# The first chunk's queries and keys are read from PSUM without copies, and PSUM banks are chosen by the place of their last reader

## The chip, the cores and the metric

One Trainium2 chip, all 8 of its cores; each core computes one element of the batch, and no core talks to another. The metric is the device time in microseconds of the slowest core, the median of several runs. A core has TensorE (matrix products, PE in the rows, PEld its weight loads), VectorE (DVE), ScalarE (ACT), GpSimd (POOL) and SyncE (SP, here used for its DMA queue). Products land in PSUM, eight banks of 128 x 512 words; everything else lies in one SBUF array that the rows call arena.

## The reference, cut to what matters

```python
mod = c_act @ w_ada + b_ada                       # six vectors of 1024
h   = rmsnorm(x, norm1_g) * (1 + sc1) + sh1
q, k, v, fg, xin, bg, cg = split(h @ w_in)
q = rmsnorm(q per head of 64, q_norm_g);  k = rmsnorm(k per head, k_norm_g)
logf = log_sigmoid(fg + b_forget);  F = cumsum(logf)
attn = softmax(q.k/8 + F[t] - F[s], causal) @ v   # 8 heads
conv = bg * causal_dwconv3(cg * xin)
x  = x + g1 * (concat(attn, conv) @ w_out)
h2 = rmsnorm(x, norm2_g) * (1 + sc2) + sh2
u  = causal_dwconv3(h2 @ w_up)                    # 2 x 2816 channels
x  = x + g2 * ((silu(u_gate) * u_val) @ w_down)
```

x is 2048 tokens by 1024 for each core. What the change touches is the line with q and k: each is divided, head by head, by the root of its mean square, and q is scaled by the two norm weights and by 1/8.

## The kernel before, in words

The 2048 tokens are 16 tiles of 128, in four chunks of four tiles (512 tokens). One Python list, SEQ, sets the order of everything. `build_sequence` walks TensorE's units in a written order (`tensor_order`), adds up planner costs, and puts each unit of the other engines at a planned time behind the product it reads; the list is sorted by that time, and each engine's program walks it and takes the units that are its own. So every engine works strictly in the order of this list, and semaphores say when a unit may start.

The units of this text, with their lines in the kernel before:

- ns, xn (lines 673 to 678 on ScalarE, 811 on VectorE): mean square and normalisation of one x tile, which SyncE's queue has loaded (line 1129; the next load of a buffer is issued when xn has read it). nb (557): its eight transposes on TensorE. ev (832): eight VectorE operations that scale and shift them into HT, the left side of all projections.
- v, fg, qk, cx, cc, cb (533): projections, eight products of 128 x 512 each, issued as two halves of four. fg is the forget gate. qk 4 to 7 are the keys and qk 0 to 3 the queries, two heads each. cx, cc, cb are the three inputs of the convolution, for four channel groups j.
- fe (695, 697), f1, f2, f3 (844 to 867): logarithm of the forget gate on ScalarE and its running sum on VectorE.
- For each qk: qc (874) copies the bank to SBUF on VectorE; sq (704) squares the copy on ScalarE; fin (568) is one product that sums the squares by head; rl (712, 714) makes 1/root of it, RS, by Ln and Exp on ScalarE; then km (1041) multiplies copy and RS on GpSimd, two half-width operations, into the keys KPAD, or qm (885, 890) does it on VectorE for the queries QPAD, two multiplications and two small copies. Copies, squares and RS have two buffers each, so unit k waits until unit k - 2 has been read.
- For each conv group: xs (721) copies cx on ScalarE; cz (900 to 903) multiplies it with cc on VectorE; ct (911 to 917) is the three-tap convolution; bs (728) copies cb; cm (1050) multiplies on GpSimd. There is one buffer of each, so xs of group j + 1 waits for cm of group j.
- s, ex, p, el, em (598/602, 736, 615, 748/750, 948): scores, exponential, product with v, and division for attention. mod (576) and g1, g2 (584): the rest of the modulation vectors. oa, o: output projection. u, sc, st, si, gt, ya, yb, y (632, 765, 966/969, 769, 983/1103, 649): the ConvFFN.

The stages: modulation and weight loads (0 to 46 us), chunk 0's projections (to 121 us) in the order v 0 to 3, fg, qk 4 to 7 with fin one unit late, four times cx cc cb, qk 0 to 3 with fin one unit late; then the projections of chunks 1 to 3, each interleaved with the attention of the chunk before; then the last attention with output projections; then, from 494 us, the ConvFFN.

PSUM banks are given out ahead of time by `_take` while the list is walked: each TensorE unit gets, of the banks allowed in its phase, the one whose last user was allocated longest ago; it must wait for the semaphores of that bank's last readers. In the first phase all eight banks are open to projections; from the first score unit on, banks 0 to 3 belong to scores (in pairs), 4 and 5 to p, 6 and 7 to the rest.

## Time and profile before

| what | us |
|---|---|
| median of 3 runs | 982.5 (980.69 to 983.4) |
| the profiled execution's own time | 982.84 |
| its span on the slowest core, core 5 | 981.3 (all cores: 976.1 to 981.3) |
| TensorE busy in products | 873.4 (89%) |
| VectorE busy | 579.5 (59%) |
| ScalarE busy | 465.1 (47%) |
| GpSimd busy | 192.1 (20%) |

All rows are of core 5 unless they say otherwise. The times are microseconds from the span's start. A row of the timeline gives start, length, engine, line, operation, output and inputs with shapes, count, and in square brackets how long the engine was idle before it and what ended that. A product's own length includes its way through the array, so eight products in a row show by their starts, not by their lengths, how fast they go.

### The profile page before, as it was taken

To read this page: it belongs to the slowest core of one execution; us is meant where nothing else is said; L and a number is where in the kernel's file an instruction comes from. 1 tells how busy PE (TensorE), PEld (TensorE's weight loads), DVE (VectorE), ACT (ScalarE), POOL (GpSimd) and SP (SyncE) were. 2 spreads that over 40 slices of the span, in tenths; PEclk is the share of its full clock that TensorE was granted. 3 is DMA by queue.
4 is the path that set the end of the run, shared out by engine and by line. 5 is a ranking of instruction groups with operands and counts; after the bars stand their busy time and mean duration, and the time that the engine had idled before them with its cause. 6 is when DMAs were issued, how large, how long until landed. Compare 5 with 4: busy or idle time off the path is not lost.

```text
span 981.3 us, 15231 instructions; the slowest of 8 cores (976.1 to 981.3 us)
## 1 busy us (share of the span) xinstructions
PE 873.4 (89%) x4640; PEld 410.7 (42%) x4640; DVE 579.5 (59%) x886; ACT 465.1 (47%) x686; POOL 192.1 (20%) x226
## 2 busy tenths in 40 slices
PE   1268788798989897989999999999999999999998
PEld 1124344344434343434444444444444444444443
DVE  4546765664564344435456888884665778778422
ACT  2324565578667776778733444543202444434000
POOL 3005123105102621000002333230001332331000
PEclk9989999899999999999999999999999999999999
DMA  8996154343101211823448877662634435331232
GB/s 163 186 202 138 45 97 83 90 83 49 33 23 47 71 45 44 203 99 126 137 137 208 147 122 135 111 106 46 212 108 110 84 65 85 65 65 22 76 139 86
DMA packets 29311, 100.38 MB, mean 102 GB/s; under 512 B 3248, under 2 KB 4528, under 8 KB 28848
## 3 DMA queue, kind: packets, MB, share of 16 engines
q0 software_dynamic: 13968, 47.73, 29.7%
q1 hardware_dynamic: 15264, 51.67, 15.7%
q8 instruction: 41, 0.67, 0.3%
q14 instruction: 38, 0.31, 0.1%
HBM read 129.29 MB, written 16.78 MB: 149 GB/s over the span
## 4 chain that ended last, share of the span: by engine, by line
PE 66%; DVE 10%; issue 8%; DMA 7%; ACT 6%; POOL 2%; ACTq 0%; DVEq 0%; POOLq 0%; SPq 0%
PE ps L632 23%; PE ps L533 16%; PE ps L649 14%; PE ps L598 5%; PE ps L615 5%; DMA arena<-w_v 4%; DVE arena L966 3%; DMA arena<-x 2%; DVE arena L969 2%; ACT arena L736 1%; DVE arena L832 1%; DVE arena L874 1%; ACT arena L673 1%; PE ps L557 1%; ACT arena L712 1%
## 5 line engine op out<-in xcount | busy, mean ns | idle before, releaser
L632 PE MATMUL ps<-arena 128*128 128x512 bf16 x1408 | 305.8, 379 | 2.5 <-DVE arena L969 2.5
L533 PE MATMUL ps<-arena 128*128 128x512 bf16 x1056 | 270.3, 392 | 30.8 <-DVE arena L874 14.8
L632 PEld LDWEIGHTS ps<-arena 128*128 128x128 bf16 x1408 | 137.4, 98 | 169.2 <-issue 4.6
L533 PEld LDWEIGHTS ps<-arena 128*128 128x128 bf16 x1056 | 101.3, 100 | 156.3 <-issue 57.3
L736 ACT ACTIVATE arena<-ps 128x1024 bf16<-128x1024 f32 (+2 forms) x160 | 140.7, 894 | 51.2 <-PE ps L602 28.4
L649 PE MATMUL ps<-arena 128*128 128x512 bf16 x704 | 153.6, 379 | 0.9 <-DVE arena L969 0.9
L966 DVE SCALAR_TENSOR_TENSOR arena<-ps,arena 128x1023 f32<-128x1023 f32 x88 | 112.5, 1279 | 61.1 <-POOL arena L1078 32.6
L765 ACT ACTIVATE arena<-ps,arena 128x1024 f32<-128x1024 f32 x88 | 96.1, 1106 | 53.6 <-PE ps L632 53.6
L969 DVE SCALAR_TENSOR_TENSOR arena<-ps,arena 128x1022 f32<-128x1022 f32 x88 | 112.7, 1281 | 9.5 <-DVE arena L966 0.5
L649 PEld LDWEIGHTS ps<-arena 128*128 128x128 bf16 x704 | 68.5, 98 | 82.3 <-issue 1.3
L598 PE MATMUL ps<-arena 128*128 128x512 bf16 (+1 forms) x320 | 89.6, 352 | 9.0 <-ACT arena L736 8.4
L615 PE MATMUL ps<-arena 128*128 128x512 bf16 (+1 forms) x320 | 85.2, 349 | 0.0
L769 ACT ACTIVATE arena<-arena 128x1024 f32<-128x1024 f32 x44 | 46.5, 1058 | 75.2 <-DVE arena L969 74.6
L832 DVE TENSOR_SCALAR arena<-ps,arena 128x128 bf16<-128x128 bf16 x240 | 63.0, 334 | 11.1 <-PE ps L557 10.9
L1007 POOL DMA_DIRECT2D arena<-w_up x44 | 25.0, 569 | 214.2 <-PE ps L632 192.3
L673 ACT ACTIVATE arena<-arena 128x1024 bf16<-128x1024 f32 x32 | 33.7, 1053 | 67.4 <-DMA arena<-x 34.5
L996 DVE TENSOR_TENSOR arena<-ps,arena 128x512 f32<-128x512 f32 x32 | 22.1, 689 | 69.6 <-PE ps L649 69.5
L1103 POOL TENSOR_TENSOR arena<-arena 128x1024 bf16<-128x1024 f32 x20 | 47.0, 2351 | 78.0 <-DVE arena L969 78.0
L1041 POOL TENSOR_TENSOR arena<-arena 64x512 bf16<-64x512 f32 x32 | 40.4, 1263 | 67.6 <-ACT arena L714 64.4
L764 ACT ACTIVATE arena<-ps 128x2 f32<-128x2 f32 x44 | 7.6, 172 | 92.3 <-PE ps L632 92.3
L598 PEld LDWEIGHTS ps<-arena 128*128 128x128 bf16 x320 | 30.1, 99 | 40.2 <-issue 15.1
L956 DVE TENSOR_TENSOR arena<-ps,arena 128x512 f32<-128x512 f32 x32 | 21.6, 686 | 38.5 <-PE ps L533 35.5
(85 smaller groups left out, 660.6 us busy)
## 6 DMA issues: line engine op xcount, KB each, us to landing
arena<-w_up POOLq DMA_DIRECT2D x44, 512.0 KB, 5.6
arena<-x SPq DMA_DIRECT2D x32, 512.0 KB, 4.6
arena<-w_ada POOLq DMA_DIRECT2D x24, 512.0 KB, 7.5
arena<-x1d SPq DMA_DIRECT2D x24, 512.0 KB, 4.3
x1d<-arena SPq DMA_DIRECT2D x16, 512.0 KB, 2.8
out<-arena SPq DMA_DIRECT2D x16, 512.0 KB, 2.9
arena<-w_down POOLq DMA_DIRECT2D x22, 256.0 KB, 7.1
arena<-w_out SPq DMA_DIRECT2D x8, 512.0 KB, 4.0
```

What stands on the lines that cost most here:

```text
L533: ins = pe.matmul(bank(BANK[u]), lhs, rhs, start=kc == 0, stop=kc == 7)
L598: ins = pe.matmul(P[:, off:off + n], KPAD[:, h, kb * 128:(kb + 1) * 128], QPAD[:, h, q0:512], start=True, stop=kind == "f")
L615: ins = pe.matmul(A[:, q0:512], VT[kb][:, h // 2, c0:c0 + 128], PT[i % 3][:, off:off + n], start=kb == 4 * tc, stop=i in GROUP_END and kb ...
L632: ins = pe.matmul(P[:, t2 * 512:(t2 + 1) * 512], UPAN[idx % 3][:, kc, gv * 128:(gv + 1) * 128], H2T[kc][:, hf * 1024 + t2 * 512:hf * 1024 ...
L649: ins = pe.matmul(bank(BANK["y", hf, g]), GT[j][:, t8 * 128:(t8 + 1) * 128], WDN[:, j, nh * 512:(nh + 1) * 512], start=j == 0, stop=j == N ...
L736: act.activation(out=PT[i % 3][:, 0:width], in_=bank(BANK["s", i], 2)[:, 0:width], func=AF.Exp).then_inc(s["a_p"], 1)
L765: act.activation(out=AC[n % 4], in_=P, func=AF.Copy, scale=pk["fcw"][:, 3 * cc + 2:3 * cc + 3]).then_inc(s["a_sc"], 1)
L769: act.activation(out=AC[(2 * idx) % 4], in_=AC[(2 * idx) % 4], func=AF.Silu).then_inc(s["a_silu"], 1)
L832: dve.tensor_scalar(out=dst, in0=P[:, c * 128:(c + 1) * 128], scalar1=a[:, c:c + 1], scalar2=b, op0=ALU.mult, op1=ALU.add).then_inc(s["v_e ...
L966: dve.scalar_tensor_tensor(out=ac[:, 1:1024], in0=P[:, 0:1023], scalar=pk["fcw"][:, 3 * cc + 1:3 * cc + 2], in1=ac[:, 1:1024], op0=ALU.mul ...
L969: dve.scalar_tensor_tensor(out=ac[:, 2:1024], in0=P[:, 0:1022], scalar=pk["fcw"][:, 3 * cc:3 * cc + 1], in1=ac[:, 2:1024], op0=ALU.mult, o ...
L1103: pool.tensor_tensor(out=GT[j], in0=AC[(2 * idx) % 4], in1=AC[(2 * idx + 1) % 4], op=ALU.mult).then_inc(s["p_gt"], 1)
```

## The change

What it does, in four parts.

1. In chunk 0 (tc = 0) the eight qc copies are gone. sq reads the bank of qk directly (ScalarE, waits for pe_qk), qm reads it directly too, and the keys' multiplication moves from GpSimd (km) to VectorE, as a new unit kd with the new semaphore v_k: two half-width operations that read the bank and RS. The bank of a qk unit is therefore released by qm or kd, not by qc. Chunks 1 to 3 keep qc, sq, km and qm as they were; their semaphore values are smaller by 8.
2. The planned time of sq in chunk 0 is 0.1 us behind its product, not 0.9. By the list, the order of TensorE's units is unchanged in the whole kernel, and so is every engine's order but for the units of chunk 0 that go or are replaced, and for sq, which now stands earlier among ScalarE's units. ScalarE's order there was fe, sq 4, rl 4, sq 5, rl 5, ns 6, sq 6, rl 6, sq 7, xs 0, rl 7 and becomes fe, sq 4, sq 5, rl 4, sq 6, rl 5, ns 6, sq 7, rl 6, xs 0, rl 7. Ahead of attention it was bs 3, sq 0, rl 0, ns 8, sq 1, rl 1, sq 2, rl 2 and becomes bs 3, sq 0, sq 1, rl 0, ns 8, sq 2, rl 1, sq 3, rl 2, ex 0, rl 3. VectorE's order becomes f1, f2, kd 4, ev 5, f3, kd 5, xn 6, kd 6, kd 7, cz 0, ct 0, cz 1, ..., and later ev 7, qm 0, xn 8, qm 1, qm 2, vc 4 (the copy of v 4), qm 3.
3. `_take` now picks the bank whose last reader stands earliest in SEQ. That rotates many banks in the rest of the kernel. The waits that differ in more than the bank's number or the semaphore's count lie in chunk 0, at the first score units, and around the start of the ConvFFN. At the passage to attention: v 4 now waits for the Ln of rl 1 (before: for the copy of query unit 0); score unit 0 waits for the Ln of rl 2 and for ev 7 (before: rl 1 and the copy of unit 2); fin 3 waits for the multiplications of qm 2, since it takes the bank of qk 2 (before: an old rl); mod 0 waits for the copy vc 4 (before: ev 7); score units 1 and 2 take the same bank pair as unit 0 and wait for ex 0 and ex 1. In the ConvFFN u 5 waits for st 3 (before: the residual of o 14) and u 12 for the copies of g2 (before: st 9).
4. The phases of the bank rules are written anew; the sets of banks allowed come out as before, but that the two-bank rule begins at v 4, a unit ahead of the first score unit. qk 0 to 3 of chunk 0 may not take banks 0 and 1. SyncE's last wait on p_k falls from 32 to 24, and POOL's first km waits for the weight copy as k == 9.

```diff
--- before.py
+++ after.py
...
@@ -220,11 +220,12 @@
             put(now + 4.5, ("f2",) + key)
             put(now + 7.0, ("f3",) + key)
         elif u[0] == "qk":
-            put(now + 0.1, ("qc",) + key)
-            put(now + 0.9, ("sq",) + key)
+            if u[1]:
+                put(now + 0.1, ("qc",) + key)
+            put(now + (0.9 if u[1] else 0.1), ("sq",) + key)
         elif u[0] == "fin":
             put(now + 0.1, ("rl",) + key)
-            put(now + 1.5, ("km" if u[2] >= 4 else "qm",) + key)
+            put(now + 1.5, ("qm" if u[2] < 4 else "km" if u[1] else "kd",) + key)
         elif u[0] == "cx":
             put(now + 0.1, ("xs",) + key)
         elif u[0] == "cc":
@@ -290,7 +291,7 @@
 
     tc, k = divmod(n - 1, 8)
     if k < 4:
-        return "p_k", 8 * tc + 2 * (k + 1)
+        return ("p_k", 8 * (tc - 1) + 2 * (k + 1)) if tc else ("v_k", 2 * (k + 1))
     return "v_q", 16 * tc + 4 * (k - 4) + 2
 
 
@@ -299,8 +300,24 @@
 FREED = {}
 _used = {b: (-1, []) for b in range(8)}
 
+READER = {"me": "mm", "v": "vc", "fg": "fe", "fin": "rl", "cx": "xs", "cc": "cz", "cb": "bs", "mod": "md", "s": "ex", "oa": "ra", "o": "rb",
+          "u": "st", "ya": "ye", "y": "ye"}
+
+
+def read_at(key):
+
+    kind = key[0]
+    if kind in READER:
+        return AT[(READER[kind],) + key[1:]]
+    if kind == "A":
+        return AT["em", key[1]]
+    if kind in ("g1", "g2"):
+        return AT["gb", key[1] + (0 if kind == "g1" else 2)]
+    return min(AT[(k,) + key[1:]] for k in ("ev", "ea", "cp", "qc", "kd", "qm") if (k,) + key[1:] in AT)
+
 
 def _take(key, choices, readers):
+
     b = min(choices, key=lambda c: max(_used[x][0] for x in c))
     BANK[key] = b[0]
     waits = {}
@@ -309,7 +326,7 @@
             waits[sem] = max(waits.get(sem, 0), val)
     FREED[key] = sorted(waits.items())
     for x in b:
-        _used[x] = (len(BANK), readers)
+        _used[x] = (read_at(key), readers)
 
 
 _one = lambda *bs: [(b,) for b in bs]
@@ -320,22 +337,28 @@
     if _u[0] == "h":
         _u = _u[1]
     _k = N[_u]
-    if _u[0] in ("s", "u") and _phase < {"s": 1, "u": 2}[_u[0]]:
-        _phase = {"s": 1, "u": 2}[_u[0]]
-    _misc = _one(6, 7) if _phase == 1 else _one(*range(8))
+
+    if _u[0] == "s":
+        _phase = 1 if ITEMS[_u[1]][0] < 2 else 2
+    if _u[0] == "v" and _u[1] >= 4:
+        _phase = 1 if _u[1] < 12 else 2
+    if _u[0] == "u":
+        _phase = 3
+    _misc = [_one(*range(8)), _one(6, 7), _one(6, 7), _one(*range(8))][_phase]
     if _u[0] == "me":
         _take(_u, _one(4, 5, 6, 7), [("v_me", _k)])
     elif _u[0] == "nb":
         if _u[1] < 4:
             _take(_u, _one(0, 1, 2, 3), [("a_ev", 4 * (_u[1] + 1))] if _u[1] % 2 else [("v_ev", n_ev(_u[1]))])
         else:
-            _take(_u, _one(6, 7) if _phase else _misc, [("v_ev", n_ev(_u[1]))])
+            _take(_u, _one(6, 7) if _phase == 3 else _misc, [("v_ev", n_ev(_u[1]))])
     elif _u[0] == "v":
         _take(_u, _misc, [("v_v", _k)])
     elif _u[0] == "fg":
         _take(_u, _misc, [("a_e", _k)])
     elif _u[0] == "qk":
-        _take(_u, _misc, [("v_qc", _k)])
+
+        _take(_u, _misc if _u[1] or _u[2] >= 4 else _one(*range(2, 8)), [("v_qc", _k - 8)] if _u[1] else [fin_read(_k)])
     elif _u[0] == "fin":
         _take(_u, _misc, [("a_rln", _k)])
     elif _u[0] == "cx":
@@ -353,7 +376,7 @@
     elif _u[0] == "p" and (_u[1] == 0 or GROUP_OF[_u[1]] != GROUP_OF[_u[1] - 1]):
         _take(("A", GROUP_OF[_u[1]]), _one(4, 5), [("v_norm", GROUP_OF[_u[1]] + 1)])
     elif _u[0] in ("oa", "o"):
-        _take(_u, _one(6, 7) if _phase == 1 else _one(4, 5, 6, 7), [("v_res", 2 * _u[1] + (1 if _u[0] == "oa" else 2))])
+        _take(_u, _one(6, 7) if _phase == 2 else _one(4, 5, 6, 7), [("v_res", 2 * _u[1] + (1 if _u[0] == "oa" else 2))])
     elif _u[0] == "u":
         _n = _u[1]
         _take(_u, [(0, 1), (2, 3)] if _n < 4 else [(0, 1), (2, 3), (4, 5), (6, 7)], [("v_stt", 2 * _n + 2)])
@@ -589,7 +612,9 @@
                     if u[1] == 0:
                         pe.wait_ge(s["v_oh"], 17)
                     if h == 0 and kind == "m":
-                        pe.wait_ge(s["p_k"], 8 * (tc + 1))
+                        pe.wait_ge(s["v_k"], 8)
+                        if tc:
+                            pe.wait_ge(s["p_k"], 8 * tc)
                         pe.wait_ge(s["d_kf%d" % tc], 32)
                     pe.wait_ge(s["v_q"], 16 * tc + 4 * (h // 2 + 1))
                     freed(u)
@@ -697,11 +722,15 @@
                     act.activation(out=FE, in_=FE, func=AF.Ln, bias=ONE1, scale=1.0).then_inc(s["a_l"], 1)
                 elif u[0] == "sq":
                     k = N[u]
-                    act.wait_ge(s["v_qc"], k)
                     if k > 2:
                         act.wait_ge(s["pe_ss"], k - 2)
                         act.wait_ge(s["a_sq"], k - 2)
-                    act.activation(out=SQ[k % 2], in_=QC[k % 2], func=AF.Square).then_inc(s["a_sq"], 1)
+                    if u[1]:
+                        act.wait_ge(s["v_qc"], k - 8)
+                        act.activation(out=SQ[k % 2], in_=QC[k % 2], func=AF.Square).then_inc(s["a_sq"], 1)
+                    else:
+                        act.wait_ge(s["pe_qk"], k)
+                        act.activation(out=SQ[k % 2], in_=bank(BANK[("qk",) + u[1:]]), func=AF.Square).then_inc(s["a_sq"], 1)
                 elif u[0] == "rl":
                     k = N[u]
                     act.wait_ge(s["pe_ss"], k)
@@ -866,9 +895,9 @@
                         dve.wait_ge(s["v_q"], 16 * tc)
                     dve.scalar_tensor_tensor(out=FT, in0=HI, scalar=pk["c2"], in1=FE, op0=ALU.mult, op1=ALU.add).then_inc(s["v_f"], 1)
                 elif u[0] == "qc":
-                    k = N[u]
+                    k = N[u] + 8
                     dve.wait_ge(s["pe_qk"], k)
-                    if k > 2:
+                    if k > 10:
                         sem, val = fin_read(k - 2)
                         dve.wait_ge(s[sem], val)
                     dve.tensor_copy(out=QC[k % 2], in_=bank(BANK[("qk",) + u[1:]])).then_inc(s["v_qc"], 1)
@@ -876,18 +905,27 @@
                     _, tc, n = u
                     k = N["rl", tc, n]
                     dve.wait_ge(s["a_rs"], k)
-                    dve.wait_ge(s["v_qc"], k)
+                    src = QC[k % 2] if tc else bank(BANK["qk", tc, n])
                     if tc:
+                        dve.wait_ge(s["v_qc"], k - 8)
 
                         dve.wait_ge(s["pe_s"], LAST_SCORE[tc - 1, n] + 1)
                     for h in (2 * n, 2 * n + 1):
                         rows, z = halves(h)
-                        dve.scalar_tensor_tensor(out=QPAD[rows, h, :], in0=QC[k % 2][rows, :], scalar=GQK[rows, :],
+                        dve.scalar_tensor_tensor(out=QPAD[rows, h, :], in0=src[rows, :], scalar=GQK[rows, :],
                                                  in1=RS[k % 2][rows, :], op0=ALU.mult, op1=ALU.mult).then_inc(s["v_q"], 1)
                     for h in (2 * n, 2 * n + 1):
                         rows, z = halves(h)
                         dve.wait_ge(s["v_f"], 6 * (tc + 1))
                         dve.tensor_copy(out=QPAD[z:z + 32, h, :], in_=FT[z:z + 32, :]).then_inc(s["v_q"], 1)
+                elif u[0] == "kd":
+                    _, tc, n = u
+                    k = N["rl", tc, n]
+                    dve.wait_ge(s["a_rs"], k)
+                    for h in (2 * (n - 4), 2 * (n - 4) + 1):
+                        rows, z = halves(h)
+                        dve.tensor_tensor(out=KPAD[rows, h, 0:512], in0=bank(BANK["qk", tc, n])[rows, :], in1=RS[k % 2][rows, :],
+                                          op=ALU.mult).then_inc(s["v_k"], 1)
                 elif u[0] == "cz":
                     _, tc, j = u
                     k = N[u]
@@ -1027,8 +1065,8 @@
                     _, tc, n = u
                     k = N["rl", tc, n]
                     pool.wait_ge(s["a_rs"], k)
-                    pool.wait_ge(s["v_qc"], k)
-                    if k == 1:
+                    pool.wait_ge(s["v_qc"], k - 8)
+                    if k == 9:
                         pool.wait_ge(s["p_wfg"], 1)
                     for h in (2 * (n - 4), 2 * (n - 4) + 1):
                         rows, z = halves(h)
@@ -1046,7 +1084,8 @@
                     pool.wait_ge(s["v_conv"], 3 * N[u])
                     if tc == 3 and j == 0:
                         pool.wait_ge(s["pe_md"], 16)
-                    pool.wait_ge(s["p_k"], 2 * before(u, "km"))
+                    if before(u, "km"):
+                        pool.wait_ge(s["p_k"], 2 * before(u, "km"))
                     pool.tensor_tensor(out=CONV[tc][:, j, :], in0=XS, in1=AV, op=ALU.mult).then_inc(s["p_cv"], 1)
                 elif u[0] == "fold":
                     kc = u[1]
@@ -1147,7 +1186,7 @@
                         sp.wait_ge(s["pe_qk"], 32)
                     else:
                         sp.wait_ge(s["v_q"], 64)
-                        sp.wait_ge(s["p_k"], 32)
+                        sp.wait_ge(s["p_k"], 24)
                     for t in (2 * u[1], 2 * u[1] + 1):
                         sp.dma_start(out=X5[t], in_=Dm["x"][rows(t), :]).then_inc(s["d_x5%d" % t], 16)
                 elif u[0] == "rb":
```

## Rows read from the trace of the kernel before

**Rows 1.** Windows: busy us (counts) of PE, PEld, DVE, ACT, POOL; clock, DMA, GB/s

```profile
71.30:74.50 3.20, 3.20 (x9) 1.19 (x10) 0.68 (x2) 1.84 (x3) 0.88 (x1) 0.53 0.97 198
...
120.00:494.00 374.00, 332.48 (x1973) 161.05 (x1971) 190.14 (x398) 260.66 (x386) 71.97 (x61) 0.97 0.33 82
494.00:981.30 487.30, 475.92 (x2255) 217.56 (x2253) 322.74 (x347) 160.66 (x213) 94.59 (x131) 1.00 0.48 106
```

**Rows 2.** Timeline of TensorE from the first fin (L568) to the second score

```profile
71.26 0.58 PE L568 MATMUL ps<-arena 128*128 128x512 bf16 x1 [3.10 <-ACT arena L704]
71.64 3.22 PE L533 MATMUL ps<-arena 128*128 128x512 bf16 x8
...
79.18 0.38 PE L568 MATMUL ps<-arena 128*128 128x512 bf16 x1 [1.93 <-ACT arena L704]
...
82.29 0.38 PE L568 MATMUL ps<-arena 128*128 128x512 bf16 x1 [0.99 <-ACT arena L704]
...
91.58 13.97 PE L533 MATMUL ps<-arena 128*128 128x512 bf16 x64
108.64 0.59 PE L568 MATMUL ps<-arena 128*128 128x512 bf16 x1 [3.09 <-ACT arena L704]
...
113.44 0.38 PE L568 MATMUL ps<-arena 128*128 128x512 bf16 x1 [0.69 <-ACT arena L704]
...
120.60 0.27 PE L598 MATMUL ps<-arena 128*128 128x256 bf16 x1 [0.22 <-DVE arena L890]
```

**Rows 3.** Groups by line and shape, 60 to 125 us: count, busy us, mean ns, idle

```profile
L1041 POOL TENSOR_TENSOR arena<-arena 64x512 bf16<-64x512 f32 x8 | 10.1, 1264 | 28.6 <-ACT arena L714 26.3 <-DVE arena L874 2.0
...
L885 DVE SCALAR_TENSOR_TENSOR arena<-arena 64x512 bf16<-64x512 f32 x8 | 6.0, 747 | 1.0 <-ACT arena L714 0.9
L712 ACT ACTIVATE arena<-ps,arena 128x512 f32<-128x512 f32 x8 | 5.5, 688 | 6.4 <-PE ps L568 6.4
L874 DVE COPY arena<-ps 128x512 f32<-128x512 f32 x8 | 5.3, 680 | 4.2 <-POOL arena L1041 4.2
L714 ACT ACTIVATE arena<-arena 128x512 f32<-128x512 f32 x8 | 5.0, 630 | 0.7
L704 ACT ACTIVATE arena<-arena 128x512 bf16<-128x512 f32 x8 | 5.0, 628 | 5.8 <-DVE arena L874 5.7
...
L811 DVE TENSOR_SCALAR arena<-arena 128x1024 bf16<-128x1024 f32 x5 | 3.7, 745 | 11.0 <-ACT arena L678 11.0
```

**Rows 4.** The same view, 120 to 300 us: attention's division

```profile
L948 DVE TENSOR_TENSOR arena<-ps,arena 64x512 bf16<-64x512 f32 x17 | 11.7, 688 | 9.3 <-ACT arena L750 9.1
```

**Rows 5.** Timeline: loads of x 6 and 7, fe, ns 6, ev 5, sq, xs 1, bs 3

```profile
60.64 7.01 SPq L1129 DMA_DIRECT2D arena<-x  x2
...
66.98 0.72 ACT L697 ACTIVATE arena<-arena 128x512 f32<-128x512 f32 x1
...
76.49 1.04 ACT L673 ACTIVATE arena<-arena 128x1024 bf16<-128x1024 f32 x1
...
76.93 2.10 DVE L832 TENSOR_SCALAR arena<-ps,arena 128x128 bf16<-128x128 bf16 x8
...
78.30 0.63 ACT L704 ACTIVATE arena<-arena 128x512 bf16<-128x512 f32 x1
...
90.86 0.60 ACT L721 ACTIVATE arena<-ps 128x512 f32<-128x512 f32 x1 [3.94 <-POOL arena L1050]
...
104.38 0.60 ACT L728 ACTIVATE arena<-ps 128x512 f32<-128x512 f32 x1 [1.15 <-DVE arena L901]
```

**Rows 6.** DMA issues between 60 and 61 us: x tile 6, us to landing

```profile
arena<-x SPq DMA_DIRECT2D x1, 512.0 KB, 11.5
```

**Rows 7.** Timeline of TensorE: the ConvFFN's first unit

```profile
493.61 3.62 PE L632 MATMUL ps<-arena 128*128 128x512 bf16 x16
```

**Rows 8.** The same on core 2: its second score unit and its ConvFFN's first

```profile
120.36 0.27 PE L598 MATMUL ps<-arena 128*128 128x256 bf16 x1 [0.22 <-DVE arena L890]
...
490.66 3.62 PE L632 MATMUL ps<-arena 128*128 128x512 bf16 x16
```

More of the change, by code:

```diff
@@ L31 @@
     "a_rd", "a_sc", "a_car", "a_silu",
-    "v_set", "v_oh", "v_gqk", "v_me", "v_a1", "v_xn", "v_ev", "v_v", "v_f", "v_qc", "v_q", "v_z", "v_conv", "v_md", "v_a2",
+    "v_set", "v_oh", "v_gqk", "v_me", "v_a1", "v_xn", "v_ev", "v_v", "v_f", "v_qc", "v_k", "v_q", "v_z", "v_conv", "v_md", "v_a2",
     "v_g", "v_norm", "v_res", "v_stt", "v_gt", "v_y",
```

## The prediction, made before the changed kernel was run

> **What bounds the kernel now.** I read the page's shares first, then windows by stage, then TensorE's timeline with its idle times, and last the timeline of the other engines where it idles. In the ConvFFN TensorE is busy 475.9 of 487.3 us, so that stage is bound by TensorE and only moves as a whole; in the middle stage it is busy 332.5 of 374.0, with ScalarE at 260.7 and VectorE at 190.1, no engine full [rows 1]. The change works earlier, in chunk 0. There every fin product waits for a square: idle 3.10, 1.93, 0.99, 3.09 and 0.69 us in the rows [rows 2]. The squares wait in turn for the copies out of PSUM (5.7 us in all), and a copy waited 4.2 us for GpSimd's multiplication, since the copy's buffer was not free [rows 3]. That ring (copy, square, sum, root, multiplication on GpSimd, next copy) is the bound from 68 to 82 us. From 82 to 105.5 TensorE runs without a gap, and the convolution's single buffers run beside it.
>
> TensorE's clock belongs to the price. In the 64 products from 91.58 a product takes 13.97 / 64 = 0.218 us, the granted clock at its upper level, 2.4 GHz. Behind the idle 3.10 us the eight products from 71.64 take 3.22 us, some 0.4 each, with a granted clock of 0.53 in that stretch [rows 1], nearly all of it the lower level, 1.2 GHz: 1.7 us lost on top of the wait. Behind 1.93 us of idleness nothing of the kind is seen [rows 2].
>
> **First part, key units (66 to 82 us).** Until the forget gate's Ln ends at 66.98 + 0.72 = 67.70 [rows 5] all stays: TensorE's order is the same, and that Ln stands behind x tile 5's statistics. Then sq 4 follows at 67.8, where its product is long done; before, it stood behind three VectorE operations and the copy. I take 0.63 for the square, as from SBUF (0.628); PSUM reads of ScalarE bound it from above by 0.688, and by 0.60 from below [rows 3, 5]. It ends at 68.43, and fin 4 starts 0.25 later (in the trace 78.30 + 0.63 to 79.18 [rows 2, 5]), at 68.7 against 71.26. TensorE idles 0.5 us, not 3.1, and keeps its clock. Eight products are 1.75: qk 6 ends at 70.65, fin 5 follows without a wait (sq 5 ended at 69.1), nb 5 takes 0.4, qk 7 ends at 73.1, and fin 6 goes at once, its square done. ScalarE meanwhile: rl 4 at 69.3 (fin's 0.38 and some 0.2 for the signal), 0.69 + 0.63 and gaps to 70.7; sq 6 to 71.5; rl 5 to 73.0; ns 6, which takes 1.8 (76.49 to 78.30 [rows 5]), to 74.9; sq 7 to 75.5. So fin 7 comes at 75.75 against 82.29: **6.5 us earlier**.
>
> What hides ns 6 is thin: tile 6 is issued at 60.64 and lands 11.5 later, at 72.1, and is wanted at 73.05 [rows 5, 6]. Each microsecond by which it comes later than that is one lost.
>
> **Second part, convolution (to fin 0).** TensorE from fin 7 needs what it needs now, 105.55 - 82.29 = 23.3, and would be done at 99.0. The convolution's chain ends later. It begins with VectorE: kd 4 (from 71.1), ev 5 with its 2.10 us [rows 5], f3, kd 5 from about 75.5 to 76.95, xn 6 (0.745), kd 6 to 79.2, kd 7. No row shows kd itself, but attention's division has its form, one operand from PSUM, one from SBUF, 64 x 512, and takes 0.688 [rows 4]; the bounds are 0.68 (the plain copy) and 1.264 (GpSimd's multiplication of the same size) [rows 3]; I take 0.69, so 1.45 for a pair. rl 6 ends at 77.0, xs 0 at 77.65, rl 7 at 79.1, so kd 7 runs from 79.35 to 80.8. In the trace bs 3 starts 104.38 - 90.86 = 13.5 us after xs 1 [rows 5]; that is two whole turns of the chain and some 1.7 from an xs to its bs, so a turn is 5.9, and without xs's 0.6 and a gap of 0.3 the part from cz to cm is 5.0. So cz 0, ct 0 and cm 0 give xs 1 at 85.8; it stands at 90.86 now. Nothing in the chain behind it changes. So bs 3 starts at 99.3 and ends at 99.9, sq 0 at 100.6, fin 0 at 100.85 against 108.64: **7.8 earlier**. The two copies and the last ct, behind which sq 0 stood, are off this path. TensorE waits 1.85, below the 1.93 that left the clock alone.
>
> **Third part, passage to attention.** Eight products at 0.218 and nb 7, and sq 1 already done, give fin 1 at 103.3 against 113.44, 10.1 earlier. The new bank waits take some of that back. rl 0 ends at 102.85, ns 8 at 104.7, sq 2 at 105.4, fin 2 at 105.65. v 4 waits for the Ln of rl 1 (to 106.4, where TensorE was free at 105.9), score unit 0 for the Ln of rl 2 (108.5, free at 107.3). VectorE: ev 7 from 101.8 to 103.9, qm 0 (two at 0.747 [rows 3], two small copies: 2.1) to 106.1, xn 8, qm 1 from 107.0, qm 2 from 109.2, its multiplications done at 110.7: fin 3 at 110.9, free at 109.9. vc 4 follows qm 2 to 112.0, so mod 0 starts at 112.25, a microsecond late, and score unit 1 at 112.8 against 120.60. The four new waits sum to 4.1 us, in pieces below 1.3. Score units 1 and 2 on one pair wait for ex 0 and ex 1, which are done by then: nothing, with VectorE's qm as the cover; uncovered it would be about 1.5 us each. The gain on entry to attention is again **7.8 us**.
>
> **What is costed at nothing.** Behind that point TensorE's units, their order and their waits are the same, no DMA is due at a fixed time any more (the late loads are issued on progress), and rotated banks have readers as old as before. u 5 now waits for st 3, but between u 3 and u 5 stand two output products and u 4, 7 us by the 3.6 of such a unit [rows 7], against some 4 for that chain (an estimate: one activation and two VectorE passes of 1024); uncovered it would be some 4, once. u 12 waits for the copies of g2, two units earlier. GpSimd loses eight operations that nobody misses.
>
> **The rule that speaks against it.** Attention's division reads PSUM and takes 0.688; the queries' multiplication reads SBUF and takes 0.747 [rows 3, 4]. The Trainium skill, VectorE: DVE Perf Modes, Rules for kernel authors, says to accept the plain rate from PSUM or, for many operations, to copy to SBUF first. Its section The TRN2 errata — SBUF-src ops pay a fixed extra latency per instruction gives a fixed 120 cycles from PSUM against 58 from SBUF; by that estimate twelve operations on the path cost 12 x 0.065 = 0.8 us more, and the time would be 975.6.
>
> **Sum.** The profiled execution took 982.84: 981.3 of span and 1.5 around it. 982.84 - 7.8 = 975.0. The runs' median is 0.3 lower than that execution: **974.8**.
>
> **Rivals.**
> (a) Part of it: 977 to 979.6, 15 in 100. Tile 6 lands 2 us later than before, or kd and qm read PSUM at 0.9 and more, or the gap before fin 0 drops the clock (1.7). Against it: the copies' 0.68 from PSUM.
> (b) More: 970 to 972, 14 in 100. On core 2 the way from the second score to the ConvFFN takes 490.66 - 120.36 = 370.3, on core 5 373.0 [rows 2, 7, 8], with the same instructions. If the slowest core loses less there, or the new bank waits are shorter than my 4.1, up to 3 us more are gained.
> (c) The gain is absorbed or small: 980 to 983, 7 in 100. The middle stage idles for many small reasons; for it, ScalarE is the next engine after TensorE; against it, ScalarE has 30% free there, and nothing in its order changes. VectorE at GpSimd's 1.264 ends here too: 12 operations on the path (kd 5 to 7, the multiplications of qm 0 to 2) x 0.55 = 6.6 lost, 981.4.
> (d) Slower: VectorE reads a bank slowly while TensorE writes others and ScalarE squares beside it. It decides from 0.72 + 7.8 / 12 = 1.37 us per operation; at 1.65 the twelve cost 11.2 and the kernel 986. Nothing in the rows comes near, every PSUM read of this width is below 0.70: 4 in 100.
> The forecast keeps 60 in 100, its own range 972 to 977.
>
> **How the numbers follow.** A difference of 0.3% (2.9 us) is about what a measurement tells from none. Faster: forecast, (a), (b), 0.89; within: 0.07; slower: 0.04. The range for 8 in 10 takes in most of (a) and (b): 971 to 979.
>
> **What would show it.** Fin 4 near 68.7, fin 7 near 75.8, fin 0 near 100.9, the second score near 112.8, the ConvFFN near 486, no half clock at 71 and 109; kd at 0.69. It is wrong if xs 0 or ns 6 waits for x, if kd is above 0.9, if fin 0 comes after 103, or if the ConvFFN starts less than 5 us earlier with the second score early.

## The result, and the profile after

The changed kernel takes 973.91 us (median of 4 runs, 973.3 to 977.28) against 981.63 for the kernel before in the same comparison (4 runs, 980.69 to 983.4): ratio 0.9924, interval 0.9912 to 0.9936, so 0.8% faster. The forecast was 974.8 with the range 971 to 979. The profiled execution took 973.3 by its own time, which is the lowest of the four. In some executions, whatever the kernel, cores show a lower granted clock from start to end (0.96 for 0.98) and take 10 us more or longer; of e1 to e4 only the other cores are read.

The page of the kernel after, its span and the busy time of the engines:

```profile
span 971.6 us, 15201 instructions; the slowest of 8 cores (967.8 to 971.6 us)
...
PE 870.9 (90%) x4640; PEld 409.9 (42%) x4640; DVE 578.8 (60%) x886; ACT 464.2 (48%) x686; POOL 182.2 (19%) x218
```

The busy times hardly tell the change: VectorE 579.5 to 578.8, ScalarE 465.1 to 464.2, GpSimd 192.1 to 182.2 (the eight multiplications that left it, 10.1 by [rows 3]). The time came from waits. The timeline of TensorE on core 1, the slowest, from nb 4 (the transposes with which the stretch begins) to the first unit of the ConvFFN, answers [rows 2, 7]:

```profile
61.27 1.01 PE L580 MATMUL ps<-arena 128*128 128x128 bf16 x8 [5.27 <-DVE arena L840]
...
68.90 0.38 PE L591 MATMUL ps<-arena 128*128 128x512 bf16 x1 [0.20 <-ACT arena L733]
69.12 1.89 PE L556 MATMUL ps<-arena 128*128 128x512 bf16 x8
...
75.62 0.38 PE L591 MATMUL ps<-arena 128*128 128x512 bf16 x1 [0.28 <-ACT arena L733]
...
100.60 0.38 PE L591 MATMUL ps<-arena 128*128 128x512 bf16 x1 [1.71 <-ACT arena L733]
...
103.00 0.38 PE L591 MATMUL ps<-arena 128*128 128x512 bf16 x1
...
105.44 0.38 PE L591 MATMUL ps<-arena 128*128 128x512 bf16 x1 [0.33 <-ACT arena L733]
105.92 1.02 PE L556 MATMUL ps<-arena 128*128 128x512 bf16 x4
107.81 0.38 PE L623 MATMUL ps<-arena 128*128 128x512 bf16 x1 [0.87 <-ACT arena L741]
...
108.30 1.03 PE L556 MATMUL ps<-arena 128*128 128x512 bf16 x4
110.34 0.38 PE L591 MATMUL ps<-arena 128*128 128x512 bf16 x1 [1.02 <-DVE arena L915]
111.57 0.54 PE L599 MATMUL ps<-arena 128*128 128x1 bf16 x16 [0.85 <-DVE arena L865]
112.07 0.27 PE L623 MATMUL ps<-arena 128*128 128x256 bf16 x1
...
112.34 3.50 PE L556 MATMUL ps<-arena 128*128 128x512 bf16 x8
...
484.32 3.62 PE L657 MATMUL ps<-arena 128*128 128x512 bf16 x16
```

L591 is fin, L733 the square, L741 the Ln of rl, L915 qm and L865 the copy of a v unit. Fin 4 waits 0.20 us where it waited 3.10, and the eight products behind it take 1.89, not 3.22 [rows 2]: the clock stays up. Fin 7 waits 0.28 for 0.99, fin 0 1.71 for 3.09, fin 1 nothing for 0.69. From 105 us there are new waits, on score unit 0 (L623, for rl 2), fin 3 (for qm 2) and mod 0 (L599, for vc 4).

Cores differ in when they start the stretch, so I measured each core's segments from its own nb 4. The slowest cores of the two profiled executions:

| segment | before, core 5 | after, core 1 | difference |
|---|---|---|---|
| start to nb 4 | 60.76 | 61.27 | +0.5 |
| nb 4 to fin 7 | 21.5 | 14.35 | -7.2 |
| fin 7 to fin 0 | 26.35 | 25.0 | -1.4 |
| fin 0 to second score unit | 12.0 | 11.5 | -0.5 |
| second score unit to ConvFFN | 373.0 | 372.3 | -0.8 |
| ConvFFN to the end | 487.7 | 487.3 | -0.4 |

The gain up to the second score unit is 9.0 us on these cores, and by the ranges of all eight (59.3 to 60.1 before, 50.5 to 51.0 after) 8.3 to 9.6. Behind it nothing changed: the cores spread from 369.9 to 374.1 us in the middle stage before and from 369.5 to 372.3 after.

### The profile page after: what moved, and what is told of

Read it like the earlier page. It is cut to its first block, busy times and chain, and to the rows that moved or that the text cites. A ratio compares the mean times of both kernels' runs of the same rounds, so it can differ in the third digit from the quotient of the medians.

```text
span 971.6 us, 15201 instructions; the slowest of 8 cores (967.8 to 971.6 us)
## 1 busy us (share of the span) xinstructions
PE 870.9 (90%) x4640; PEld 409.9 (42%) x4640; DVE 578.8 (60%) x886; ACT 464.2 (48%) x686; POOL 182.2 (19%) x218
## 4 chain that ended last, share of the span: by engine, by line
PE 66%; DVE 11%; issue 8%; DMA 6%; ACT 6%; POOL 1%; DVEq 0%; ACTq 0%; POOLq 0%; SPq 0%
PE ps L657 23%; PE ps L556 17%; PE ps L674 15%; PE ps L623 5%; PE ps L640 5%; DMA arena<-w_v 4%; DVE arena L1004 3%; DVE arena L1007 2%; DVE arena L861 1%; DMA arena<-x 1%; ACT arena L765 1%; DVE arena L903 1%; ACT arena L698 1%; PE ps L580 1%; ACT arena L741 1%
## 5 line engine op out<-in xcount | busy, mean ns | idle before, releaser
L657 PEld LDWEIGHTS ps<-arena 128*128 128x128 bf16 x1408 | 137.4, 98 | 169.2 <-issue 4.6
L556 PEld LDWEIGHTS ps<-arena 128*128 128x128 bf16 x1056 | 100.7, 100 | 156.1 <-issue 56.3
L674 PEld LDWEIGHTS ps<-arena 128*128 128x128 bf16 x704 | 68.5, 98 | 82.2 <-issue 1.3
L623 PE MATMUL ps<-arena 128*128 128x512 bf16 (+1 forms) x320 | 89.0, 349 | 9.1 <-ACT arena L765 7.9
L623 PEld LDWEIGHTS ps<-arena 128*128 128x128 bf16 x320 | 29.9, 98 | 40.6 <-issue 15.5
L640 PEld LDWEIGHTS ps<-arena 128*128 128x128 bf16 x320 | 30.1, 98 | 31.6 <-issue 1.2
L994 DVE TENSOR_TENSOR arena<-ps,arena 128x512 f32<-128x512 f32 x32 | 21.7, 688 | 36.4 <-PE ps L556 33.8
```

The source lines that it names most:

```text
L556: ins = pe.matmul(bank(BANK[u]), lhs, rhs, start=kc == 0, stop=kc == 7)
L623: ins = pe.matmul(P[:, off:off + n], KPAD[:, h, kb * 128:(kb + 1) * 128], QPAD[:, h, q0:512], start=True, stop=kind == "f")
L640: ins = pe.matmul(A[:, q0:512], VT[kb][:, h // 2, c0:c0 + 128], PT[i % 3][:, off:off + n], start=kb == 4 * tc, stop=i in GROUP_END and kb ...
L657: ins = pe.matmul(P[:, t2 * 512:(t2 + 1) * 512], UPAN[idx % 3][:, kc, gv * 128:(gv + 1) * 128], H2T[kc][:, hf * 1024 + t2 * 512:hf * 1024 ...
L674: ins = pe.matmul(bank(BANK["y", hf, g]), GT[j][:, t8 * 128:(t8 + 1) * 128], WDN[:, j, nh * 512:(nh + 1) * 512], start=j == 0, stop=j == N ...
```

## The experiments

Ten kernels were run. Beside the ratio each is read by the same segments: nb 4 to fin 7, to fin 0, to the second score unit, and from there to the ConvFFN. They are the lowest and highest of all eight cores, but of cores 6 and 7 for e1, 2 to 7 for e3, and 0 to 3, 6 and 7 for e4. The ratio is to the kernel before on the same chip; those of e1 to e4 are given but not used.

| kernel | fin 7 | fin 0 | second score | to ConvFFN | ratio |
|---|---|---|---|---|---|
| before | 20.7-21.7 | 47.1-48.1 | 59.3-60.1 | 369.9-374.1 | |
| the change | 14.2-14.8 | 39.0-39.5 | 50.5-51.0 | 369.5-372.3 | 0.9924 |
| e1, bank rule alone | 20.7-21.1 | 47.0-47.4 | 61.3-62.8 | 371.9-372.6 | 1.0075 |
| e2, the change, old bank rule | 15.3-16.4 | 38.8-39.9 | 50.5-51.6 | 370.3-375.0 | 0.9918 |
| e3, copies kept, square first, new rule | 14.0-15.2 | 39.9-41.2 | 56.0-57.7 | 369.7-371.7 | 0.999 |
| e4, the change, square late | 18.0-18.3 | 41.4-41.7 | 54.6-55.1 | 370.2-373.1 | 1.0023 |
| e5, banks by hand | 14.0-14.8 | 38.9-39.8 | 50.4-51.4 | 370.0-374.0 | 0.9936 |
| e6, banks by hand, vc 4 early | 14.0-15.0 | 38.8-39.7 | 48.2-49.3 | 369.0-373.4 | 0.9898 |
| e7, vc 4 early alone | 14.2-14.7 | 39.0-39.7 | 50.7-51.3 | 369.9-375.6 | 0.9929 |
| e8, the change again | 14.2-15.2 | 39.0-39.9 | 50.4-51.3 | 369.7-373.2 | 0.9925 |
| e9, before, square first | 14.0-14.7 | 39.8-40.8 | 49.6-50.6 | 370.0-373.4 | 0.9914 |
| e10, e9 for all four chunks | 14.4-15.2 | 40.3-41.3 | 50.1-51.0 | 377.6-382.1 | 0.9987 |

### e1: the new bank rule alone

The theory of the prediction was that all the gain comes from the units of chunk 0 and the new rule only costs waits; the rival, that other banks help by themselves.

```diff
--- before
-        _used[x] = (len(BANK), readers)
+        _used[x] = (read_at(key), readers)
```

with `read_at`, `READER` and the phases of the change; qc, sq, km and qm stay.

> The kernel before with the new bank rule alone; copies, squares and GpSimd's multiplications as they were. Theory A (the gain is the way of queries and keys through chunk 0): from nb 4 to fin 0 nothing changes (47.9 us on core 5), fin 4 waits 3 us as before; at the passage v 4 now waits for the last copy, about 2 us later, so the time is that of before or up to 3 us above it (981.5 to 985). Rival B (the bank rule brings the gain, by removing waits for banks): more than half of it is here, under 978.

Up to fin 0 it is the kernel before; the second score unit comes 2 to 3 us later, as expected. TensorE of core 7:

```profile
107.11 0.38 PE L591 MATMUL ps<-arena 128*128 128x512 bf16 x1 [3.09 <-ACT arena L727]
...
116.92 1.02 PE L556 MATMUL ps<-arena 128*128 128x512 bf16 x4 [1.80 <-DVE arena L897]
```

The fins wait as before (3.09 at fin 0, as in [rows 2]), and the second row is the cost: v 4 gets the bank of a query unit and waits 1.80 us for its copy (L897), which stands among VectorE's last units of the chunk. The rule alone gives nothing and takes some.

### e2: the change with the old bank rule

```diff
--- after
+FORCE = {("s", 0): 0, ("s", 1): 0}
 def _take(key, choices, readers):
+    if key in FORCE:
+        choices = [(FORCE[key], FORCE[key] + 1)]
...
-        _used[x] = (read_at(key), readers)
+        _used[x] = (len(BANK), readers)
```

Without the two forced pairs the old rule would hand score unit 0 a bank whose reader waits for a product that stands behind it on TensorE, which by the list would never end; that form was not run.

> The changed kernel with banks chosen by the order of allocation as before, but score units 0 and 1 put by hand on banks 0 and 1 (score unit 0 would otherwise wait for qm 3, which waits for fin 3 behind it). Theory A: nb 4 to fin 0 as in the changed kernel, about 39.3 us, and 972 to 976 in all; score unit 2 now waits for qm 3, which should cost up to 1 us more at the passage, while v 4 and fin 3 wait less. Rival B: the rule carries the gain, over 978.

The profiled execution took 974.57 us, within the 972 to 976 that were expected. Fin 7 comes up to 1.6 us later than in the change, fin 0 and the second score unit at the same time. TensorE of core 7, fin 7 and mod 0:

```profile
76.27 0.38 PE L596 MATMUL ps<-arena 128*128 128x512 bf16 x1 [1.50 <-DVE arena L932]
...
110.80 0.54 PE L604 MATMUL ps<-arena 128*128 128x1 bf16 x16 [2.14 <-DVE arena L870]
```

Fin 7 takes a bank that kd 5 (L932) reads last and waits 1.50 for it; the convolution's chain, which ends later anyway, hides that. At mod 0 one wait of 2.14 stands where the new rule has 1.02 at fin 3 and 0.85 at mod 0, and score unit 0 waits 1.00 for 0.87. So once the units hold their banks longer the new rule saves a wait at fin 7, but nothing up to the second score unit.

### e3: copies kept, the square reads the bank first, new rule

Two theories of why the fins came late: the ring of buffers, GpSimd's multiplication included, as I had written; or only that the square stood behind the copy. Here copies, buffers and km stay, and the square no longer waits for the copy.

```diff
--- after
-            if u[1]:
-                put(now + 0.1, ("qc",) + key)
+            put(now + 0.1, ("qc",) + key)
...
+                    if u[1] == 0:
+                        dve.wait_ge(s["a_sq"], k)
```

and km, qm as before. The copy waits for the square, so that one engine at a time reads the bank.

> New bank rule; in chunk 0 ScalarE squares straight from the bank at the early planned place, VectorE then still copies (behind the square, since two engines may not read one bank), and GpSimd still multiplies the keys from the copy. Theory A1 (what gains is that the square no longer waits for the copy): fin 4 at 8 us behind nb 4, fin 7 within 1 us of the changed kernel, 973 to 977. Rival A2 (the buffers' ring and GpSimd's 1.26 us are what binds, so the copy has to go): fin 6 and fin 7 wait 2 us and more, fin 0 comes 3 us or more behind the changed kernel's, 977 to 981.

Fin 7 comes at 14.0 to 15.2, as in the change: the ring is not the bound. At the passage most of the gain is lost: the second score unit comes 3 us before the kernel before's, not 9, and the 973 to 977 us that were expected were missed. TensorE of core 6, v 4:

```profile
109.55 1.86 PE L556 MATMUL ps<-arena 128*128 128x512 bf16 x4 [5.13 <-DVE arena L903]
```

v 4 takes the bank of qk 3 and waits 5.13 us for its copy (L903), which stands behind qm 0 and qm 1 on VectorE. That is e1's wait, made larger because TensorE is now early. The new rule looks at where the last reader stands in the list, and the list counts planned times; VectorE is late against the plan here. e9 below is the same without the rule.

### e4: the change with the square planned late

```diff
--- after
-            put(now + (0.9 if u[1] else 0.1), ("sq",) + key)
+            put(now + 0.9, ("sq",) + key)
```

> The changed kernel with the squares planned 0.9 us behind their products as before, so that ScalarE's order is sq 4, rl 4, sq 5, rl 5, ns 6, sq 6, rl 6, sq 7 again. If the place in ScalarE's order matters: fin 5 about 0.8, fin 6 about 3, fin 7 about 3.4 us later than in the changed kernel, xs 1 about 2 us later, fin 1 again behind ns 8, in all 3 to 4 us above it (977). If removing the copies is enough: within 1 us of it.

TensorE of core 7, fin 6 and fin 1:

```profile
75.28 0.38 PE L591 MATMUL ps<-arena 128*128 128x512 bf16 x1 [1.73 <-ACT arena L733]
...
106.01 0.38 PE L591 MATMUL ps<-arena 128*128 128x512 bf16 x1 [1.91 <-ACT arena L733]
```

With the square behind rl and ns 6 in ScalarE's order, fin 7 comes 3.6 us later than in the change and the second score unit 4.1. No copies with a late square keeps about half of the gain, so the early place is needed for the rest. The other half alone, a square early in the list that still waits for the copy, was not run. Against it stand only rows: sq 4 and sq 0 had no other unit of ScalarE's to overtake, waited for the copy [rows 3], and their fins waited 3.10 and 3.09 us [rows 2].

### e9: the kernel before, with only the square first

```diff
--- before
-            put(now + 0.9, ("sq",) + key)
+            put(now + (0.9 if u[1] else 0.1), ("sq",) + key)
...
-                    act.wait_ge(s["v_qc"], k)
...
+                    if u[1]:
+                        act.wait_ge(s["v_qc"], k)
+                        act.activation(out=SQ[k % 2], in_=QC[k % 2], func=AF.Square).then_inc(s["a_sq"], 1)
+                    else:
+                        act.wait_ge(s["pe_qk"], k)
+                        act.activation(out=SQ[k % 2], in_=bank(BANK[("qk",) + u[1:]]), func=AF.Square).then_inc(s["a_sq"], 1)
...
+                    if u[1] == 0:
+                        dve.wait_ge(s["a_sq"], k)
```

The last two lines stand ahead of the copy. Banks by the old rule, copies, km on GpSimd: of the change only the square, which reads the bank and is planned early.

> The kernel before with one thing changed: in chunk 0 ScalarE squares from the bank at the early place and the copy waits for the square; banks by the old rule, copies, GpSimd's multiplications and all buffers as before. Theory S (the whole gain is that the square no longer stands behind the copy; e3's loss at the passage came from v 4 taking the bank of the last query, 5.1 us): fin 7 at 14.4 us and fin 0 at 40.9 us behind nb 4, the second score at about 51.2, the time within 1 us of the changed kernel. Rival: copies and GpSimd still cost at the passage, second score at 53 or later, 2 us and more above it.

Ratio 0.9914 [0.99 to 0.9928], 974.8 us; the change itself, run again beside it (e8), 0.9925 [0.9912 to 0.9938], 976.0. The two can't be told apart. TensorE of core 6, fin 7, fin 0 and score unit 0:

```profile
75.12 0.38 PE L568 MATMUL ps<-arena 128*128 128x512 bf16 x1 [0.22 <-ACT arena L708]
...
101.22 0.38 PE L568 MATMUL ps<-arena 128*128 128x512 bf16 x1 [2.83 <-ACT arena L708]
...
109.03 0.38 PE L598 MATMUL ps<-arena 128*128 128x512 bf16 x1 [1.71 <-DVE arena L880]
```

Fin 0 comes some 1 us later than in the change, because GpSimd's multiplications slow VectorE's first turn of the convolution (rows in the last section). The passage gives it back: from fin 0 to the second score unit it is 9.8 us for 11.5 (e2, with the old rule but without copies, needs 11.8, so banks that only qm frees fit as the cause), and the second score unit is even earlier (49.6 to 50.6 against 50.4 to 51.3; 51.2 was expected). So the square alone, free of the copy and early in the list, gives the whole gain of the change. What the rest of the change gains at fin 0 it pays at the passage, and no difference in time is left that these runs measure.

### e8: the change again

> The changed kernel again beside the others, on this chip: 0.992 of the kernel before, second score at 50.8 us behind nb 4.

It repeats the segments of the first run, and gives e5, e6 and e9 their neighbour on the same chip.

### e5: banks of the passage by hand

```diff
--- after
+FORCE = {("qk", 0, 0): 2, ("qk", 0, 1): 5, ("fin", 0, 0): 6, ("nb", 7): 0, ("qk", 0, 2): 3, ("fin", 0, 1): 1, ("qk", 0, 3): 4,
+         ("fin", 0, 2): 6, ("v", 4): 7, ("s", 0): 0, ("fin", 0, 3): 6, ("mod", 0): 7, ("s", 1): 2, ("v", 5): 6, ("s", 2): 0}
```

> The changed kernel with the banks of fifteen units at the passage put by hand, so that v 4, score unit 0 and fin 3 find a bank freed early; VectorE's order is unchanged. Theory V (the passage is bound by VectorE's order ev 7, qm 0, xn 8, qm 1, qm 2, vc 4): the short waits gather into one of about 3 us ahead of mod 0, and the second score stays at 50.8 us behind nb 4; the time is that of the changed kernel or up to 2 us above, if that one long wait costs the clock. Rival W (each bank wait costs its own time): the second score comes 2 us or more earlier.

TensorE of core 4, fin 3, mod 0, and the products behind the second score unit:

```profile
108.09 0.38 PE L597 MATMUL ps<-arena 128*128 128x512 bf16 x1
...
111.77 0.56 PE L605 MATMUL ps<-arena 128*128 128x1 bf16 x16 [3.30 <-DVE arena L871]
...
112.75 3.62 PE L562 MATMUL ps<-arena 128*128 128x512 bf16 x8
```

The waits for banks on score unit 0 and fin 3 are gone, and all of it is back in one wait of 3.30 ahead of mod 0, which waits for vc 4 (L871), the copy of v 4, behind qm 2 on VectorE. The second score unit comes as in the change (50.4 to 51.4), and 977.25 us is no better than e8's 976.0. VectorE's order, ev 7, qm 0, xn 8, qm 1, qm 2, vc 4, is the bound of the passage here; a bank only decides where the wait shows.

### e6 and e7: vc 4 early, with and without these banks

```diff
--- e5 (e6), after (e7)
-            put(now + 0.1, ("vc",) + key)
+            put(now + (0.1 if u[1] != 4 else -1.3), ("vc",) + key)
```

e6 also exchanges two pairs of the list of e5: score unit 1 gets banks 0 and 1, score unit 2 banks 2 and 3.

> As e5, and the copy of v 4 (vc 4) stands ahead of qm 2 in VectorE's order; score unit 1 on the pair of unit 0. Theory V: mod 0 no longer waits behind qm 2; the second score at 48.8 us behind nb 4, 2.0 earlier than in the changed kernel, and the eight products of v 5 at 0.22 us each and not 0.43 (1.6 us more), so 3 to 3.5 us below the changed kernel, about 970.5. If VectorE's order is not what binds: within 1 us of the changed kernel.

> The changed kernel with the copy vc 4 ahead of qm 2 and nothing else; the bank rule is left to itself and now gives fin 3 the bank of v 4 and mod 0 that of qk 2. Theory V+B (both the order and the banks must be right): VectorE reaches vc 4 at 47.4 us behind nb 4 and waits for v 4, qm 2 slips behind it and mod 0 waits for qm 2's multiplications; second score at 50.8 to 51.3, the time within 1 us of the changed kernel. Rival: the order alone gives e6's 2 us.

e6 takes 972.54 us, ratio 0.9898 [0.9882 to 0.9914]: 3.5 us below e8 on the same chip and the fastest kernel of the study. TensorE of core 1, mod 0 and the same products:

```profile
109.81 0.54 PE L605 MATMUL ps<-arena 128*128 128x1 bf16 x16 [1.23 <-DVE arena L871]
...
110.58 1.89 PE L562 MATMUL ps<-arena 128*128 128x512 bf16 x8
```

The wait ahead of mod 0 falls from 3.30 to 1.23. From fin 0 to the second score unit it is 9.4 to 9.6 us on every core, for 11.5 in e8, and the unit comes 2.0 us earlier in the mean of the eight cores. 970.5 us was expected. e7, the same early copy without the banks, has its second score unit at 50.7 to 51.3 and 0.9929 [0.9911 to 0.9946]: nothing. With vc 4 earlier in the list the rule hands its bank to fin 3 and a query's bank to mod 0, and on core 1 fin 3 waits 0.94 us for vc 4 and mod 0 1.06 for a query's multiplication. Each half alone is worth nothing, both together 2 us; part of the rest may be the clock (below).

### e10: the square first in all four chunks

```diff
--- e9
-            put(now + (0.9 if u[1] else 0.1), ("sq",) + key)
+            put(now + 0.1, ("sq",) + key)
...
-                    if u[1]:
-                        act.wait_ge(s["v_qc"], k)
-                        act.activation(out=SQ[k % 2], in_=QC[k % 2], func=AF.Square).then_inc(s["a_sq"], 1)
-                    else:
-                        act.wait_ge(s["pe_qk"], k)
-                        act.activation(out=SQ[k % 2], in_=bank(BANK[("qk",) + u[1:]]), func=AF.Square).then_inc(s["a_sq"], 1)
+                    act.wait_ge(s["pe_qk"], k)
+                    act.activation(out=SQ[k % 2], in_=bank(BANK[("qk",) + u[1:]]), func=AF.Square).then_inc(s["a_sq"], 1)
...
-                    if u[1] == 0:
-                        dve.wait_ge(s["a_sq"], k)
+                    dve.wait_ge(s["a_sq"], k)
```

> As e9, but squares first from the bank, copies behind them, in all four chunks. In chunks 1 to 3 only two banks serve all projections, and the trace of before has TensorE wait 21 us in all there for the copy that frees a bank, but 1.7 us for a square. Theory T (the square belongs in front only where TensorE waits for the fin product and banks are plenty): each of the 24 copies comes 0.7 us or more later, the way from the second score to the ConvFFN grows from about 370.5 to 376 or more, the kernel is 5 us or more above e9. Rival: squares first help wherever they are, 2 us or more below e9.

982.07 us, ratio 0.9987 [0.9977 to 0.9997]: the gain of chunk 0 is lost again in the middle stage, 377.6 to 382.1 us against 370.0 to 373.4 in e9. The waits of TensorE from 112 to 484 us on core 6 of e10 (what it waited for: us in all, times, the longest):

```profile
PE ps L533 <- DVE arena L875: 20.8, 12, 3.9
...
PE ps L576 <- DVE arena L875: 6.0, 4, 1.8
...
PE ps L557 <- DVE arena L875: 5.3, 4, 1.5
```

and the same view of the kernel before, core 5, from 120 to 494 us:

```profile
PE ps L533 <- DVE arena L874: 14.8, 10, 3.6
...
PE ps L557 <- DVE arena L874: 3.6, 4, 1.6
...
PE ps L576 <- DVE arena L874: 2.7, 4, 1.1
```

There the units share banks 6 and 7 with everything but attention, and what TensorE waits for is the copy (L874, L875) that frees the bank. Putting the square ahead of it holds the bank longer: the three waits go from 21.1 to 32.1 us, the stage gets some 9 us longer in the mean of the cores. The same edit is a gain where TensorE waits for the sum and has eight banks, and a loss where it waits for a bank. The edit also moves the squares forward among ScalarE's units, and no run separates that from the longer hold.

## Why the prediction was right, and which steps were off

**What bounds chunk 0.** Right that the fins' waits for squares are the price of the stretch; too broad in its cause. I named a ring from the copy through GpSimd's multiplication to the next copy. e9 and e3 keep copies, buffers and GpSimd and lose nothing up to fin 7; the link was the copy ahead of the square, and the late place of the square in ScalarE's list (e4). That a copy waited 4.2 us for GpSimd [rows 3] was no bound once nothing urgent stood behind that copy. The sum was not hurt, as either cause goes away with the change.

**First part, 6.5 us.** It was 7.2 on the slowest cores: nb 4 to fin 7 took 14.35, where my steps gave 75.75 - 60.76 = 15.0. ScalarE of core 1:

```profile
71.10 0.60 ACT L733 ACTIVATE arena<-ps 128x512 bf16<-128x512 f32 x1 [0.32 <-PE ps L556]
71.60 0.68 ACT L741 ACTIVATE arena<-ps,arena 128x512 f32<-128x512 f32 x1
...
72.95 1.06 ACT L698 ACTIVATE arena<-arena 128x1024 bf16<-128x1024 f32 x1
...
99.76 1.08 ACT L733 ACTIVATE arena<-ps 128x512 bf16<-128x512 f32 x2
```

Square 6 starts at 71.10 and is 0.60 long, yet the next activation starts at 71.60: lengths overlap, a unit costs 0.50 where another follows. The two squares of the last row take 1.08 together. I added full lengths, 0.63 a square. Ns 6 starts at 72.95 without a wait for tile 6, so the thin cover of [rows 5, 6] held.

**Second part, 7.8 us at fin 0.** 39.3 from nb 4 for my 40.1, so 8.6. The chain of the convolution was again the bound, as written: TensorE waits 1.71 for sq 0 (predicted 1.85), and the clock stays up behind it, the step for which I used the 1.93 of [rows 2].

**The two unseen operations.** The groups of lines of core 1 between 60 and 116 us, by shape:

```profile
L915 DVE SCALAR_TENSOR_TENSOR arena<-ps,arena 64x512 bf16<-64x512 f32 x8 | 6.0, 748 | 0.3
L927 DVE TENSOR_TENSOR arena<-ps,arena 64x512 bf16<-64x512 f32 x8 | 5.5, 687 | 0.2
...
L733 ACT ACTIVATE arena<-ps 128x512 bf16<-128x512 f32 x8 | 4.6, 592 | 0.7 <-PE ps L556 0.5 <-issue 0.3
```

kd (L927) takes 0.687; I took 0.69 from attention's division (0.688, [rows 4]). qm (L915) takes 0.748 from PSUM against 0.747 from SBUF [rows 3]. Neither comes near the 0.9, 1.264 and 1.37 us an operation of rivals (a), (c) and (d). The Trainium skill (VectorE: DVE Perf Modes, The TRN2 errata — SBUF-src ops pay a fixed extra latency per instruction) gives 120 fixed cycles from PSUM for 58 from SBUF. The estimate from it, 0.065 us more an operation and 975.6 in all, is not seen in these rows: 0.748 against 0.747. The square from PSUM takes 0.592, below my lower bound of 0.60.

**Third part, the new waits.** Their places were right, all four; their sum was too high. I counted from where TensorE was free, and the brackets of the rows leave out the end of a product's own length. By the starts of the rows, with 0.22 for a fin and 0.86 for four products, TensorE waits 0.26 us at v 4 (half of what I had), 1.03 at score unit 0, 1.18 at fin 3 and 1.01 at mod 0: 3.5 us, where I wrote 4.1 (the steps themselves add up to some 3.9). The second score unit comes 50.8 after nb 4, predicted 52.0: 0.8 of the difference was there at fin 0, and the gain at the entry to attention is 9.0, not 7.8.

**What the step on the clock missed.** I asked of one idle stretch, the 1.85 ahead of fin 0, whether it would drop the clock, and called the later ones "in pieces below 1.3". On core 1 the eight products from 112.34 take 3.50 us and not 1.89; two windows, before and in them (us, busy time of the engines in turn, granted clock, share of DMA, GB/s):

```profile
112.40:115.80 3.40, 3.40 (x11) 1.22 (x9) 1.97 (x4) 0.49 (x1) 0.60 (x1) 0.51 0.23 19
105.00:112.30 7.30, 4.13 (x35) 1.87 (x35) 6.16 (x14) 5.29 (x9) 0.00 (x0) 1.00 0.25 73
```

TensorE was busy in 4.13 of 7.3 us, in pieces, and then ran at a granted clock of 0.51, the lower level, for 1.6 us of loss. But not on every core. Core 7 of the same execution had the same waits from 105 us on (1.45 for 1.71 at fin 0) and kept its clock; its mod 0 and the same eight products:

```profile
110.73 0.54 PE L599 MATMUL ps<-arena 128*128 128x1 bf16 x16 [0.85 <-DVE arena L865]
...
111.51 1.89 PE L556 MATMUL ps<-arena 128*128 128x512 bf16 x8
```

Over all cores these eight products were slow on none of 8 in the kernel before, in e6 and in e9, on 2 of 8 in the change and 2 of 8 in e8, on 6 of 8 in e7 (2.9 to 3.5 us), and on 6 of 8 in e5 (3.3 to 3.6). What decides it for a core stays open. In e7 the six that fell had waited 1.6 to 1.7 us at fin 0 and the two others 1.4, but in e8 a core with 1.3 fell. Nor is it shown what this costs the metric. In the profiled execution of the change it is at most 0.3 us: core 3 kept its clock and spans 971.3 us, against core 1's 971.6. In that of e8 the slowest core kept it. The medians fit a cost (e5, with the second score unit of e8, is 1.25 us above it, and e6 gains 3.5 us with 2.0 of them up to that unit), but the intervals of e5 and e8 overlap.

**The sum.** 982.84 - 7.8 = 975.0, lowered by 0.3 to 974.8, against 973.91. The medians differ by 7.7 us, which is the gain of the forecast (982.5 - 974.8); the 0.9 by which the time came out lower is the kernel before, at 981.63 in this comparison and 982.5 in the rows. That the gains agree so well is in part luck, as the steps on the slowest cores gained 9.0 and not 7.8. The profiled spans differ by even more, 9.7 us: the profiled execution was the lowest of four after, and near the highest before. Where in the middle stage the cores get their 369.5 to 374.1 us stays open; the same kernel gave both ends on different cores, and e8 repeated it. Core 1's 372.3 holds the 1.6 at v 5, core 3's 372.8 in e8 does not.

**Costed at nothing.** Rightly for the ConvFFN, which takes 486.7 to 489.4 us after and 487.1 to 490.2 before. Not for "GpSimd loses eight operations that nobody misses": VectorE gains by it in the first turn of the convolution (last section). The sum was not hurt, as the 5.0 us from cz to cm were taken from later turns, beside which GpSimd multiplies no keys.

## What to carry to other kernels

Where a product waits for a sum of squares, look first at what stands between the product and the square: here reading the square straight from PSUM, early in its engine's list, gave the whole gain, and taking the copies away as well added nothing to it. Do it only where TensorE waits for the result; where it waits for a bank (e10), 24 squares put ahead of the copies that free the banks added 11 us to those waits. And where a bank is waited for, find which unit of which engine is late before moving banks: e5 moved four waits into one, and only together with the order of VectorE (e6) did it buy time.
